# State-space decay matrices: the mask of a head group written by one 512-column product instead of four of 128 columns

**Trace summary.** How to read it: one execution, slowest core, us unless ns; L and a number is a source line. 1 busy time by engine, 2 the same in 40 slices (tenths; PEclk the granted TensorE clock), 3 DMA queues, 4 the chain that set the end, 5 groups by cost and what they waited for, 6 DMA issues and landing times.

```text
span 954.2 us, 12357 instructions
## 1 busy us (share of the span) xinstructions
PE 828.4 (87%) x4741; PEld 592.5 (62%) x4741; DVE 474.4 (50%) x1074; ACT 263.2 (28%) x650; POOL 199.9 (21%) x173
## 2 busy tenths in 40 slices
PE   5999898999999896999999989989899979787800
PEld 5997798989878795788888834477433323222300
DVE  5998365757565858785336334264131111111168
ACT  4221443434344246755322021020011111000100
POOL 2764434242103362110000000004211111111000
PEclk9999899999998898899999999989999999898965
DMA  8230211111034122574450195173999999999352
GB/s 313 89 90 12 88 45 45 46 45 46 1 146 153 53 79 89 201 265 154 166 189 26 64 384 233 47 309 119 361 415 425 423 424 422 420 425 416 131 191 88
DMA packets 34474, 182.15 MB, mean 191 GB/s; under 512 B 10996, under 2 KB 11652, under 8 KB 23857
## 3 DMA queue, kind: packets, MB, share of 16 engines
q1 hardware_dynamic: 25488, 159.24, 42.7%
q0 software_dynamic: 7744, 17.86, 5.4%
q10 hardware_dynamic: 1184, 4.26, 1.1%
HBM read 169.03 MB, written 20.77 MB: 199 GB/s over the span
## 4 chain that ended last, share of the span: by engine, by line
PE 58%; DVE 18%; DMA 16%; issue 3%; ACT 1%; POOL 1%; SPq 1%; DVEq 0%; POOLq 0%; ACTq 0%
PE bank L584 9%; PE bank L586 9%; PE bank L585 9%; DMA y_f<-in_w_gu 8%; PE bank L1017 7%; PE bank L577 6%; DVE r_f L1475 6%; DMA x_f<-in_w_gu 4%; PE bank L1026 3%; PE bank L768 2%; PE bank L674 1%; PE bank L800 1%; DMA x_f<-in_conv_state 1%; PE bank L708 1%; PE bank L799 1%
## 5 line engine op out<-in xcount | busy, mean ns | idle before, releaser
L1017 PE MATMUL bank<-x_f,r_f 128*64 128x512 f32 x272 | 126.2, 619 | 11.2 <-DMA y_f<-in_w_gu 10.3
L584 PE MATMUL bank<-r_r,w_r 128*128 128x268 f32 x416 | 126.5, 304 | 10.7 <-DVE w_r L1452 10.2
L586 PE MATMUL bank<-r_r,w_r 128*128 128x268 f32 x416 | 123.1, 296 | 0.0
L585 PE MATMUL bank<-y_r,w_r 128*128 128x268 f32 x416 | 123.0, 296 | 0.0
L585 PE MATMUL bank<-w_r,r_r 128*128 128x512 f32 x240 | 96.3, 401 | 0.0
L584 PEld LDWEIGHTS bank<-r_r,w_r 128*128 128x128 f32 x416 | 82.8, 199 | 15.6 <-DVE w_r L1452 10.2
L584 PE MATMUL bank<-x_r,r_r 128*128 128x512 f32 x200 | 81.8, 409 | 3.9 <-DVE w_r L1759 3.8
L585 PEld LDWEIGHTS bank<-y_r,w_r 128*128 128x128 f32 x416 | 82.9, 199 | 0.0
L586 PEld LDWEIGHTS bank<-r_r,w_r 128*128 128x128 f32 x416 | 82.5, 198 | 0.0
L586 PE MATMUL bank<-x_r,w_r 128*128 128x512 f32 x200 | 80.4, 402 | 0.0
L1017 PEld LDWEIGHTS bank<-x_f,r_f 128*64 128x64 f32 x272 | 38.0, 143 | 63.9 <-issue 63.9
(11 more groups left out here) (372 smaller groups left out, 1554.6 us busy)
## 6 DMA issues: line engine op xcount, KB each, us to landing
x_f<-in_w_gu SPq DMA_DIRECT2D x17, 2048.0 KB, 29.0
w_f<-in_w_d SPq DMA_DIRECT2D x22, 1024.0 KB, 29.7
y_f<-in_w_gu SPq DMA_DIRECT2D x10, 2048.0 KB, 28.0
w_f<-in_w_f SPq DMA_DIRECT2D x26, 512.0 KB, 3.6
w_f<-in_w_gu SPq DMA_DIRECT2D x6, 2048.0 KB, 23.0
x_f<-in_w_d SPq DMA_DIRECT2D x11, 1024.0 KB, 32.8
w_f<-in_w_t SPq DMA_DIRECT2D x5, 2048.0 KB, 7.9
y_f<-in_state POOLq DMA_DIRECT2D x8, 512.0 KB, 4.3
```

The lines of the kernel that those rows point to most:

```text
L584: pe.matmul(out, ah, bh, start=start, stop=False)
L585: pe.matmul(out, ah, bl, start=False, stop=False)
L586: return pe.matmul(out, al, bh, start=False, stop=stop)
L1017: ins = pe.matmul(out[half, :], XT[:, k, half], wgu[s][:, k, :], start=(k == 0), stop=(k == KC - 1))
```

**Starting point.**

| | us |
|---|---|
| time, median of 3 runs (lowest to highest) | 953.43 (952.93 to 953.83) |
| profiled execution, span from first to last instruction | 954.2 |
| TensorE (PE) busy | 828.4 (87%) |
| TensorE weight loads (PEld) busy | 592.5 (62%) |
| VectorE (DVE) busy | 474.4 (50%) |
| ScalarE (ACT) busy | 263.2 (28%) |
| GpSimd (POOL) busy | 199.9 (21%) |

**Reference program.**

```python
def segsum(a):
    t = a.shape[-1]
    cs = jnp.cumsum(a, -1)
    diff = cs[..., :, None] - cs[..., None, :]
    return jnp.where(jnp.tril(jnp.ones((t, t), dtype=bool)), diff, -jnp.inf)

def ssd_chunked(x, dt, a, bm, cm):
    ...
    a_cs = jnp.cumsum(ad, -1)
    lmat = jnp.exp(segsum(ad))
    cb = jnp.einsum('bclgn,bcsgn->bgcls', cc, bc)
    y_diag = jnp.einsum('bgcls,bgrcls,bcsgrp->bclgrp', cb, lmat, xd)
    decay_states = jnp.exp(a_cs[..., -1:] - a_cs)
    states = jnp.einsum('bclgn,bgrcl,bclgrp->bcgrpn', bc, decay_states, xd)
    ...
    y_off = jnp.einsum('bclgn,bcgrpn,bgrcl->bclgrp', cc, states, jnp.exp(a_cs))
```

**Change tried.** The mask is no longer added by one bf16 product of 128 columns ahead of each head's float32 product. One bf16 product of 512 columns, whose moving operand reads the same 128 mask columns four times, writes the mask into the whole bank first; the four float32 products of the heads then add to it one after the other. The float32 products, the two banks and the waits are as before. The products are marked so that the compiler's check of accumulation groups leaves them out.

```diff
                 out = pb[4 + g % 2]
+                pe.matmul(out[:, :].rearrange("p (r l) -> p r l", l=P), identb,
+                          negb.unsqueeze(1).broadcast_to((P, QPK, P)), start=True, stop=False, skip_group_check=True)
                 for r in range(QPK):
                     h = QPK * g + r
-                    pe.matmul(out[:, r * P:(r + 1) * P], identb, negb, start=True, stop=False)
                     ins = pe.matmul(out[:, r * P:(r + 1) * P], adt[:, c, h:h + 1].broadcast_to((P, P)), upper,
-                                    start=False, stop=True)
+                                    start=False, stop=True, skip_group_check=True)
                 ins.then_inc(S["l_mm"], 1)
```

**Predicted.** TensorE was taken to bound chunks 3 and 4 and stand on chunk 1's chain, VectorE to hold chunk 2. Twelve groups at 0.21 us gave 2.5 us, cut to 2.2 for waits: 951.2 us, range 950.0 to 953.2.

**Outcome.** Run time stayed within half a per cent, down by 0.42%.

The changed kernel took 951.66 us in the median (fastest 949.29), the kernel before 955.13 us beside it: a ratio of 0.9958, 95% interval 0.9948 to 0.9969. Timed once more it took 953.23 us against 954.74 us, a ratio of 0.9974 (0.9961 to 0.9988). So the change makes the kernel faster by 2.5 to 4 us, about 0.35%. The kernel before was slower beside it than the 953.43 us of its first three runs, so the gain is read from the ratios and not from 951.66 against 953.43.

What follows compares the result with a forecast made beforehand.

Steps and rivals of the forecast that it cites:

- Where the time per group comes from: State-space stage, each group: long mask 4 x 0.06 plus heads 4 x 0.22, 1.12 us against 1.33, a gain of 0.21 us.
- Chunk 2 gains nothing: State-space stage, chunk 2: VectorE holds it with work on the sample's queries, so its four groups gain nothing.
- The sum up to the end of the stage: State-space stage: 12 x 0.21 = 2.5 us from twelve of 16 groups, cut a little for waits to 2.2 us.
- waits for exponentials and VectorE that come to the front: State-space stage: waits on exponentials and VectorE's products were to take a little off 2.5 us, leaving 2.2 us.
- Later stages simply move forward: Behind the state-space stage: later stages start from its end and should move forward, with no further gain or loss.
- The number: Whole kernel: 951.2 us, a gain of 2.2 us, with a chance of 0.55 for faster by over 0.2%.
- The strongest way to the other side: Chunk 2: longer TensorE pause keeps the clock low behind it; the 2 us return with one more, 954.4 us; slower had 0.07.

**Why the prediction was right, and where it fell short.**

**The main cause.** A group of four heads takes TensorE 1.11 us instead of 1.33, because its four float32 products follow one another and no longer follow a short mask each. With all else the same, and the clock at 1.00, the last chunk takes 10.56 us instead of 11.46 us, 0.90 for four groups. When the long mask was made twice, so that a group took 1.32 us again, the last chunk took 11.43 us and the ratio to the time before was 0.9996: the gain hangs on TensorE's time per group. Of the measured gain of 2.5 to 4 us this accounts for the 2.1 us by which the stage is shorter; the cause of the rest was not shown.

**Where the time per group comes from: right.** The forecast was that the columns of the masks cost the same in one piece or in four, and that the alternation is what costs, through weight loads that a short mask leaves uncovered. Measured, the long mask takes 0.22 us, and four short masks in a row 0.23 us. A float32 product of 128 columns is two records of 0.111 us each. The diagonal products of 64 columns also take 0.108 us per record (16 records in 1.73 us), so there it is not the columns that set the pace, and what each record has to load remains; at 128 columns the two cannot be told apart, as the products of 256 columns take 0.216 us per record (8 records in 1.73 us). If the load of a float32 record takes about 0.108 us, a mask of 0.06 us hides about half of it, and the rest fits the 0.27 us that the float32 product behind a short mask takes instead of 0.22. The Trainium skill, page "TensorE: Matmul & The Clock Gate", section "LDWEIGHTS (loading the stationary operand)", has a load take as many 1.2 GHz cycles as it has columns, by estimate 107 ns for 128; the trace agrees for the float32 records of 64 columns, with its 0.108 us per record. The bf16 masks, whose weights have 128 columns too, follow one another in less, 0.06 us. With all four short masks ahead of the four products, the wait of 0.05 us stands once in a group: 1.17 us against 1.11, with every one of the four masks' weight loads still there. The change of kind itself is not what costs, as the four float32 products behind a long mask take 0.89 us, no more than behind other float32 products. So neither the number of instructions nor that of loads is the gain, but what stands ahead of a float32 load. The forecast was 0.21 us per group; it is 0.22.

**Chunk 2 gains nothing: right.** VectorE works on the sample's queries there, and TensorE waits for it. With the long mask in chunks 1 and 2 alone TensorE's pause grew from 2.64 to 3.53 us, by what four groups save, and the ratio was 0.9995. In the changed kernel the same pause is 3.54 us.

**The sum up to the end of the stage: right in size, but one term had another cause.** The forecast took 2.5 us from twelve groups and cut it to 2.2. The stage is 2.1 us shorter in one pair of traces and 2.2 in the other. Chunk by chunk, in the first pair, the gain is 0.66, 0.01, 0.49 and 0.90 us, where the forecast had 0.84 for each but the second. What is missing from 2.5 was put down to waits for exponentials and VectorE that come to the front. In chunks 3 and 4 there is no such wait: TensorE is busy 14.45 of 14.45 us and 12.18 of 12.18 us. The 0.4 us that are missing in chunk 3 are clock: its mean granted clock is 0.94 instead of 0.97, and behind the longer pause in chunk 2 the products at its head (L661) take 1.68 us in the chain of waits instead of 1.28.

**Later stages simply move forward: this step missed.** In the first pair of traces the changed kernel is 2.33 us ahead at the end of TensorE's second pause behind the stage, 3.33 us some 5 us later, and 3.6 us at the end of the span. Over the same 19 us of work around the end of that pause the granted clock is 0.91 instead of 0.83, in both traces of either kernel, as the products there stand 0.43 us apart for fewer products. From the end of the pause to the end of the span it is 572.5 and 572.7 us before and 571.2 and 571.0 us in the changed kernel. But this is not tied to the shorter work: with the long mask made twice, where the stage is no shorter and the time that of the kernel before, the clock is 0.91 there too and the rest takes 571.0 us; with the four short masks ahead of the products it is 0.91, and the rest takes 572.6 us. So that the later stages did not simply move is measured; that the change makes them faster is not shown. Over all executions whose clock is listed, the changed kernel's mean granted clock is 0.9362 against 0.9334, and the mean times differ by 3.5 us; a line fitted through span and half-clock time puts 1.4 us of this down to the clock and 2.1 us to shorter work, but it fails to split the gain in the same way where the long mask stands in half of the chunks.

**The number: in part luck.** The forecast of the time, 951.2 us, came close to 951.66 also because the kernel before took 955.13 us beside it and not 953.43: the gain of 2.2 us was too small, measured at 2.5 to 4 us.

**The strongest way to the other side** that was named, a longer pause in chunk 2 with more half-clock time behind it, was to cost about 3 us in all. The pause did grow, and the half-clock stretch did reach further into chunk 3, but it cost 0.4 us there.

**What stays open.** Why the clock behind the second pause is 0.91 in the changed kernel and 0.83 before, when the pause itself is the same, 3.54 and 3.55 us; and what the gain beyond the stage's 2.1 us comes from. The clock in that place was also 0.91 with the long mask made twice, 0.86 with it in chunks 3 and 4 alone and 0.82 with it in chunks 1 and 2 alone, one trace each, and no run moved the stage's end alone. The clock also differs from execution to execution: two traces of the kernel before show 0.83 and 0.91 over the same 20 us from 860 us on, and in the trace with the long mask in chunks 3 and 4 alone the two untouched chunks took 44.7 us instead of 43.4.

**What to carry to other kernels.**

Where short products of different kinds alternate on TensorE, look at the distance between starts, not at columns: a product too short to cover the next one's weight load makes that one wait, and it is enough to put products of a kind together. Ask of each stretch who holds it before the gains are added up: a quarter of the groups here only lengthened a wait for VectorE. And a gain of two microseconds has to be read from ratios and from a stretch at full clock, since executions of one kernel differ by more than that: the kernel before took 953.5 to 960.0 us in the runs behind the first comparison. A clock that differs behind the changed stage is not yet a part of the gain: look for it in a kernel that is not faster.

**What the runs showed of the hardware that had not been expected.**

A moving operand that reads the same 128 columns four times costs no more than a plain one: 0.22 us for 512 columns. The Trainium skill, page "TensorE: Matmul & The Clock Gate", section "Back-to-back issue gap", gives 512 columns / 2.4 + 2.5 ns, about 216 ns, as the gap of an isolated product at the higher clock, and the trace agrees with its 0.22 us.

Two kernels whose work differs in one stage alone can differ in the clock of another stage, each the same way in both of its traces: 0.83 and 0.83 against 0.91 and 0.91 over the same 19 us of work. It is no sign of a faster kernel: with the long mask made twice the clock was 0.91 there too, at a ratio of 0.9996 to the time before.
